# Query projection by own columns, sparse tiles of two heads by 64 queries, inputs of attention loaded ahead, and the FFN norm applied after the products

**Trace summary.** The page is one execution under the profiler, slowest core; times in us unless marked ns, Lnnn a source line. Parts: engine busy times, 40 slices in busy tenths (PEclk is TensorE's granted clock), DMA queues, the critical chain, the costliest instruction groups (busy, mean ns, idle before and its releaser), DMA issues. The chain is left out here.

```text
span 874.0 us, 12870 instructions; the slowest of 8 cores (863.9 to 874.0 us)
## 1 busy us (share of the span) xinstructions
PE 747.8 (86%) x4865; PEld 664.7 (76%) x4865; DVE 486.3 (56%) x892; ACT 406.6 (47%) x684; POOL 264.2 (30%) x302
## 2 busy tenths in 40 slices
PE   2599889999769438778799999999895999999995
PEld 2487778879669425567477789899794999999994
DVE  4532323567884699983889999532235333333332
ACT  4542354435446235556545556566234444443442
POOL 0011135325225413330210000670023555664550
PEclk9899999899989858899899999999696999999998
DMA  8832146673223298110000005000513866665641
GB/s 276 302 111 74 44 141 185 184 196 97 93 63 102 64 211 173 43 24 1 1 19 1 1 1 189 6 1 1 159 42 91 217 176 177 184 163 153 178 134 49
DMA packets 112645, 94.58 MB, mean 108 GB/s; under 512 B 23300, under 2 KB 101444, under 8 KB 112136
## 3 DMA queue, kind: packets, MB, share of 16 engines
q1 hardware_dynamic: 112584, 93.77, 38.7%
HBM read 82.63 MB, written 9.02 MB: 105 GB/s over the span
## 5 line engine op out<-in xcount | busy, mean ns | idle before, releaser
L1774 POOL TENSOR_TENSOR fw_w_lo<-fh_stage,fw_w_hi 128x1024 fp32r<-128x1024 f32 (+1 forms) x38 | 111.8, 2941 | 109.9 <-ACT fw_w_hi L1767 109.9
L57 PE MATMUL ff_bank<-fh_h_hi,fw_w_hi 128*128 128x260 f32 x352 | 100.3, 285 | 10.4 <-PEq L87 10.4
L766 POOL TENSOR_TENSOR pj_xt_lo<-pj_xt,pj_xt_hi 128x1024 fp32r<-128x1024 f32 x17 | 40.4, 2377 | 202.9 <-ACT pj_xt_hi L786 201.3
L59 PE MATMUL ff_bank<-fh_h_hi,fw_w_lo 128*128 128x260 f32 x352 | 100.4, 285 | 0.0
L58 PE MATMUL ff_bank<-fh_h_lo,fw_w_hi 128*128 128x260 f32 x352 | 100.3, 285 | 0.0
L57 PE MATMUL pj_zp<-pj_wk_hi,pj_xt_hi 128*128 128x304 f32 x272 | 88.8, 326 | 0.0
L58 PE MATMUL pj_zp<-pj_wk_lo,pj_xt_hi 128*128 128x304 f32 x272 | 85.8, 315 | 0.0
L59 PE MATMUL pj_zp<-pj_wk_hi,pj_xt_lo 128*128 128x304 f32 x272 | 85.5, 314 | 0.0
L1500 ACT ACTIVATE pre_probt<-at_p_t 128x512 f32<-128x512 f32 x96 | 52.2, 595 | 69.8 <-PE at_p_t L1395 69.5
L1767 ACT ACTIVATE fw_w_hi<-fh_stage 128x2048 fp32r<-128x2048 f32 (+1 forms) x38 | 63.9, 1682 | 31.6 <-PE ff_bank L59 28.7
L57 PEld LDWEIGHTS ff_bank<-fh_h_hi,fw_w_hi 128*128 128x128 f32 x352 | 67.3, 191 | 10.7 <-issue 10.7
(11 more groups left out here) (307 smaller groups left out, 1886.6 us busy)
## 6 DMA issues: line engine op xcount, KB each, us to landing
fh_stage<-in_w_gate SPq DMA_DIRECT2D x22, 512.0 KB, 4.2
fh_stage<-in_w_up SPq DMA_DIRECT2D x22, 512.0 KB, 5.5
fh_stage<-in_w_down SPq DMA_DIRECT2D x16, 704.0 KB, 4.7
pj_xt<-in_xT SPq DMA_DIRECT2D x19, 512.0 KB, 5.4
pj_x<-in_x SPq DMA_DIRECT2D x19, 512.0 KB, 4.0
pj_zf<-in_w_in SPq DMA_DIRECT2D x6, 1012.0 KB, 8.8
wo_raw<-in_w_o SPq DMA_DIRECT2D x8, 512.0 KB, 9.1
out_p_latent<-pj_zf SPq DMA_DIRECT2D x16, 128.0 KB, 3.9
```

Source lines behind the costliest of these rows:

```text
L57: pe.matmul(out, lhs[0], rhs[0], start=start, stop=False)
L59: return pe.matmul(out, lhs[1], rhs[0], start=False, stop=stop)
L766: pool.tensor_tensor(xt_lo[i % 2][:, :, :], xt[i % 2][:, :, :], xt_hi[i % 2][:, :, :].bitcast(F32), ALU.subtract).then_inc(s_lo_pool, 1)
L1774: eng.tensor_tensor(self.w_lo[a][:, at], self.stage[a][:, at], self.w_hi[a][:, at].bitcast(F32), ALU.subtract).then_inc(self.s_wlo[half], 1)
```

**Starting point.**

- time, median of 3 runs: 878.18 us (878.15 to 888.96)
- span of the profiled execution, slowest core: 874.0 us
- spans of the 8 cores: 863.9 to 874.0 us
- PE busy: 747.8 us (86%), 4,865 matmuls
- PE weight load busy: 664.7 us (76%)
- DVE, ACT, POOL busy: 486.3, 406.6, 264.2 us
- mean granted TensorE clock, slowest core: 0.928

**Task.**

```python
D_MODEL, SEQ, DEC_SEQ, PAST_LEN = 1024, 2048, 32, 512      # one prompt, one sample of 32 new frames
CHUNK, D_FF = 64, 2816                                     # 8 heads in group A, 8 (2 of keys) in B, 8 index heads
def layer(x, pos, past, ...):
    h = rms_norm(x, attn_norm)
    q_lat, kv_lat, kr_raw, qb_raw, kb_raw, vb_raw, iq_raw, ik_raw, iw = split(h @ w_in)
    qa = rms_norm(q_lat, q_a_norm) @ w_q_b                 # 8 heads of 64 + 32 (rotated)
    c_kv, k_rope = rms_norm(kv_lat, kv_a_norm), rope(kr_raw)
    qB, kB, iq, ik = partial_rope(...)                     # vB stays as it is
    # cached rows go ahead of the sample's new rows
    o_a = mla_attention(qa, c_kv @ w_kv_b, k_rope)         # dense, causal by chunks of 64
    o_b = indexed_sparse_attention(qB, kB, vB, iq, iw, ik) # softmax over the 256 best scored keys
    x = x + concat(o_a, o_b) @ w_o
    h2 = rms_norm(x, ffn_norm)
    return x + (silu(h2 @ w_gate) * (h2 @ w_up)) @ w_down
# index score of key s for query q: sum over heads of iw[h] * relu(iq[h] . ik[s])
```

**Modification.**

- Query columns: 12 tiles of w_in columns (11 of 128, one of 8) are the weights, and the core's own 260 rows, transposed, move over them; rotations of queries are a product with a permutation and two multiplications, and w_q_b is applied per head. The list of row tiles has 17 entries, keys alone.
- The first two row tiles are multiplied together while the key weights arrive; the query weights are loaded after them.
- The sample attention of each core handles 4 rows (32 partitions of heads by rows, not 2 tiles of 128).
- A query block is two chunks of 64 queries that lie apart. A sparse tile holds two heads of one chunk: per block 4 tiles of the lower chunk, with 512 keys fewer, and 4 of the upper. The choice of keys is copied to both halves by DMA.
- The index scores of block 0 use four buffers for relu, its search steps run in slots 15 and 16 (9 of them, 7 before), and 12 of the 32 index adds of block 1 run on POOL (8 before).
- Latent rows, w_kv_b, the index queries and the bias of block 1 are loaded and split during `project`; the keys of group B are transposed in slots 1 to 4 of attention.
- The FFN's input is multiplied by its gain alone during the output projection; the root mean square is applied to the gate and up products.

```diff
-ITEMS = ["Q"] * OWN + ["S"] + ["K"] * TP
+ITEMS = [0, 1, None] + list(range(2, TP))
+SEARCH_AT = {(15, 1): 5, (16, 0): 4}
+WTILES = ["I0", "I1", "I2", "I3", "L0", "L1", "L2", "W", "B0", "B1", "B2", "B3"]
+WCOLS = [HI if w == "W" else P for w in WTILES]
+FILLS = {2: ["I0", "X", "I1", "i0"], 3: ["I2", "i1", "I3", "i2", "L0"], 4: ["L1", "i3", "L2", "W", "R", "B0"],
+         5: ["B1", "b0", "B2", "b1", "B3", "b2"], 6: ["b3"] + [f"A{h}" for h in range(HA)]}
...
+                elif f in WTILES:
+                    for k in range(KD):
+                        at_ = slice(k * c, (k + 1) * c)
+                        mm = split_products(pe, to[0:c, 0:TOK], (wq_hi[w % 3][:, at_], wq_lo[w % 3][:, at_]),
+                                            (y_hi[:, k, :], y_lo[:, k, :]), k == 0, k == KD - 1)
...
+            def first_products():
+                LAG = 3
+                for k in range(KD + LAG):
+                    if k < KD:
+                        pe.wait_ge(s_whi, k + 1)
+                        pe.wait_ge(s_wlo, k + 1)
+                        both(0, k)
+                    if k >= LAG:
+                        both(1, k - LAG)
...
-                        act.activation(rel[:, q % 2, :], ibank[:, :], ACT.Relu).then_inc(s_relu, 1)
+                        act.activation(rels[q % 4], ibank[:, :], ACT.Relu).then_inc(s_relu, 1)
...
+            def load_attend(part):
+                if part == 0:
+                    block_query(at["q_lo"][1], "iq", 1, s_boot_q)
+                    for g in range(2):
+                        sp.dma_start(at["lat_rows"][g], src).then_inc(s_blat[g], 16)
+                if part == 1:
+                        sp.dma_start(to, io["w_kv"][:, half, :, :]).then_inc(s_boot_w[half], 16)
+                if part == 2:
+                    sp.dma_start(at["rel"][:, :], io["bias"][1, :, :]).then_inc(s_boot_m, 16)
...
 class Segment(Block):
-    def __init__(self, n, sparse):
+    def __init__(self, n, half=None):
         super().__init__(n)
-        self.sparse = sparse
+        self.sparse, self.half, self.H = half is not None, half, HA
+        if self.sparse:
+            self.H = HB // 2
+            self.W -= (1 - half) * 512
+            self.cut()
...
-    by_dve = [q % late.U < late.U - 1 for q in index]
+    by_dve = [q % late.U not in (3,) + (1,) * (q // late.U % 2) for q in index]
-    MASK_SLOT = [1, 23]
+    MASK_SLOT = [1, 20]
+    KB_SLOTS = range(1, 5)
...
+            def spread_rows(n):
+                w = bias_first[n].shape[1]
+                sp.wait_ge(s_mask, n + 1)
+                for half_ in range(2):
+                    sp.dma_start(bias_first[n][half_ * CHUNK:(half_ + 1) * CHUNK, :], chosen[n][0:CHUNK, 0:w]).then_inc(s_first, 16)
+                sp.wait_ge(s_first, 32 * (n + 1))
+                sp.dma_start(chosen[n][0:CHUNK, :], chosen[n][CHUNK:P, :]).then_inc(s_second, 16)
...
 # mix_out: the gain alone, on the way; the serial norm behind the products goes
+                act.activation(head.h_hi[:, d, :], x1[:, d, :], ACT.Copy, scale=g_ffn[:, d:d + 1]).then_inc(s_hhi, 1)
-            act.activation(stat[:, 2, :], stat[:, 1, :], ACT.Sqrt).then_inc(s_rstd, 1)
-            for k in range(KD):
-                act.activation(head.h_hi[:, k, :], h[:, k, :], ACT.Copy).then_inc(s_hhi, 1)
...
 # ffn: the norm on gate and up
+                dve.tensor_tensor(gate[a][:, :], bank[2 * a][:, 0:TOK], stat[:, 2, :], ALU.mult).then_inc(s_gs, 1)
+                dve.tensor_tensor(up[a][:, :], bank[2 * a + 1][:, 0:TOK], stat[:, 2, :], ALU.mult).then_inc(s_us, 1)
```

More of the change, by code:

```diff
@@ L148, in sample_attention @@
[L148 to L156, removed]
+    q_lat = sb("q_lat", [P, 2, R])
@@ L190, in loads @@
             sp.dma_start(kb[0:NEW, last, :], io["s_k"]).then_inc(in_kb, 16)
+        if part == 1:
+            sp.dma_start(qi[:, :, :], heads(scr["iq"], DI)[:, :, own]).then_inc(in_qi, 16)
+            sp.dma_start(iw[:, :], scr["iw_s"]).then_inc(in_iw, 16)
+        if part == 2:
+            for a in range(2):
+                sp.dma_start(w_k[a][0:NOPE, :, :], io["w_kT"][:, 4 * a:4 * a + 4, :]).then_inc(in_wk, 16)
+            sp.dma_start(qa[:, :, :], scr["qa"][:, :, own]).then_inc(in_qa, 16)
@@ L219, in turn, with turn_probs @@
             mm.then_inc(s_turn, 1)
-        def turn_probs(x, to):
+        def turn_probs(x):
             for j, (a, w) in enumerate(BL):
-                mm = pe.transpose(to[0:w, j * P:(j + 1) * P], prob[x][:, a:a + w], ident[:, :])
+                mm = pe.transpose(p_x[0:w, j * R:(j + 1) * R], prob[x][:, a:a + w], ident[0:R, 0:R])
             mm.then_inc(s_turn, 1)
[L226 to L262, removed]
         def sample_piece(j):
@@ L290, in sample_piece @@
                 turn(lambda b: kb[:, b, :], P, p_x)
-            if j == 5:
[L292 to L297, removed]
+            if j == 4:
+                pe.wait_ge(s_qlt, 1)
+                for a, w in HALVES:
+                    pe.matmul(p_s[0:R, a:a + w], qa[NOPE:QK, :, :], ikr_t[DI:DI + ROPE, a:a + w], start=True, stop=False)
+                    for c in range(2):
+                        mm = pe.matmul(p_s[0:R, a:a + w], q_lat[:, c, :], lat_t[:, c, a:a + w], start=False, stop=c == 1)
+                mm.then_inc(s_sa, 1)
@@ L327, in sample_piece @@
-            if j == 17:
-                for g in range(G):
-                    pe.wait_ge(s_exp, G + g + 1)
-                    turn_probs(G + g, p_b[g])
+                turn_probs(0)
+            if j == 6:
+                pe.wait_ge(s_take, 6)
+                for b, (a, w) in enumerate(BL):
+                    mm = pe.matmul(p_s[0:R, 0:KVL], probt[0][0:w, b, :], lat[0:w, b, :], start=b == 0, stop=b == len(BL) - 1)
+                mm.then_inc(s_mix, 1)
+            if j == 7:
+                pe.wait_ge(s_mixed, 1)
+                for c in range(2):
+                    mm = pe.transpose(p_x[:, c * R:(c + 1) * R], mixed[:, c * P:(c + 1) * P], ident[0:R, 0:R])
+                mm.then_inc(s_turn, 1)
@@ new lines, in sample_piece @@
+            if j == 8:
+                pe.wait_ge(s_take, 7)
+                pe.wait_ge(in_wv, 16)
+                for k in range(HA // 2):
+                    for c in range(2):
+                        mm = pe.matmul(p_s[:, k * 2 * MINE:(k + 1) * 2 * MINE], w_v[:, c, k * P:(k + 1) * P],
+                                       mixed_t[:, c, k * 2 * MINE:(k + 1) * 2 * MINE], start=c == 0, stop=c == 1)
+                mm.then_inc(s_oa, 1)
+            if j == 9:
+                pe.wait_ge(in_qb, 32)
+                pe.wait_ge(s_oat, 2)
+                for a, w in HALVES:
+                    mm = pe.matmul(p_s[0:R, a:a + w], qb[:, :, :], kb_t[:, a:a + w], start=True, stop=True)
+                mm.then_inc(s_sb, 1)
@@ L387, in sample_piece @@
-            if j == 17:
-                for g in range(G):
-                    take_probs(9 + g, g, p_b[g])
+                take(6, mixed_t[:, :, :], p_x[:, 0:2 * R])
+            if j == 8:
+                act.wait_ge(s_oa, 1)
+                a_out = p_s[:, 0:HA * MINE].rearrange("p (k x t) -> p k x t", x=2, t=MINE)
+                for x in range(2):
+                    rows = slice(x * VA, (x + 1) * VA)
+                    act.activation(mine[rows, 0:HA // 2, :], a_out[rows, :, x, :], ACT.Copy).then_inc(s_oat, 1)
@@ L504, in share, with rotate @@
     return items[len(items) * slot // slots:len(items) * (slot + 1) // slots]
-def chunks_of(kind):
-    keys = [(0, NKEY // 2), (NKEY // 2, NKEY)]
-    third = (NCOL - NKEY) // 3
-    queries = [(NKEY + a * third, NKEY + (a + 1) * third) for a in range(3)]
-    return {"Q": queries, "K": keys, "S": keys + queries}[kind]
-def rotate(eng, tmp, up, step, src, dst, at, angles, last):
+def rotate(eng, tmp, up, step, heads, angles, last):
     cos, sin = angles
@@ L557, in project @@
+        qa_own = own
+        stage = [z[:, :] for z in zk] + [w[:, 0:NKEY] for w in wstage] + [own_sq[:, c:c + 3, :].rearrange("p a t -> p (a t)")[:, 0:NKEY] for c in (0, 3)]
         S = len(stage)
@@ new lines, in _ @@
+            load_xt(1)
+            for k in range(3, KD):
+                if k == 6:
+                    load_x(0)
+                load_w(k)
+            load_xt(2)
+            sp.dma_start(own[:, :, :], io["x_own_t"]).then_inc(in_own, 16)
+            for src, dst in ((io["g_kv"], g_kv[:, :]), (io["rope16"], rope16[:, :, :, :]), (io["rope32"], rope32[:, :, :, :]),
+                             (io["ident"], ident[:, :])):
+                sp.dma_start(dst, src).then_inc(s_const, 16)
+            load_wq(0)
@@ new lines, in _, with flush @@
+            load_x(1)
+            for src, dst in ((io["perm"], perm[:, :]), (io["turn16"], turn16[:, :, :]), (io["turn32"], turn32[:, :]),
+                             (io["g_q"], g_q[:, :])):
+                sp.dma_start(dst, src).then_inc(in_qconst, 16)
+            load_wq(1)
+            load_wq(2)
+            store_later = [None]
+            def flush():
```

(164 more changed lines are left out.)

1425 lines of the change are left out of this document (733 added, 692 removed).

**Estimate beforehand.** The prediction took the matmul engine to bound nearly every stage; 31 us of work and idle-time terms of 14, 18, 9 and 8 us, less 2 us, made 78 us, so about 800 us, between 770 and 830 us.

**Outcome.** New time over old: 0.921, so faster.

The changed kernel took 809.36 us in the median (807.58 to 828.41), where the kernel before took 878.69 us beside it; the ratio is 0.921, with a 95% interval of 0.920 to 0.923.

The account below looks back on a forecast made before the run.

Parts of the forecast that it names:

- Query columns: In the projection, 216 matmuls of 472 columns (42 us) become 264 of 260 columns (32 us): 10 us less.
- The sample on 4 rows instead of 32: In the sample attention, 4 rows instead of 32 halve its matmuls: about 6 us less.
- Sparse tiles without 512 keys in half of the cases: In sparse attention, 672 matmuls take 87 us; leaving out the last 512 keys in half the cases drops a sixth, 14 us.
- The start: The engine waits 27 us for split query weights; keys first and two row tiles sharing the load bring back about 14.
- The border of projection and attention: The engine stands for 26 of 46 us behind latent rows and splitting; loading those inputs ahead takes back 18 us.
- Adds on POOL and four buffers: Where VectorE leads, index adds moved to POOL and four buffers give some 8 us.
- The FFN norm: The wait of 10.4 us ahead of the FFN goes nearly whole, 9 us.
- The extra copies of the output projection: In the output projection, more and smaller copies cost 2 us back.
- The two multiplications per FFN tile: In the FFN, two more multiplications per tile hide, as VectorE is busy for 62 of 184 us there.

**Why the prediction of about 800 us was right in size, and which of its steps missed.**

The forecast was a sum of work taken from the matmul engine and idle time taken from it, 78 us in all. Measured were 69 us (809.36 us, where the kernel before took 878.69). The main cause is the projection: its last product came 47 us earlier, 243.4 us instead of 290.8 us. Of the rest, 13.5 us come from sparse attention, 13.2 us from the fills (the stretch in which the keys and values of group A are built and the second block's index is scored), 7.7 us from the way to the FFN, and 10.2 us are given back in dense attention.

**The projection, part by part.** Mean over the 8 cores of each profile. A matmul's time is taken from its start to the start of the next one, without the engine's idle time, so that the parts add up to the time of the last product:

| part of the projection | before, us | after, us | change |
|---|---|---|---|
| matmuls of the query columns | 52.4 | 36.0 | -16.4 |
| matmuls of the sample | 32.7 | 22.0 | -10.7 |
| all other matmuls | 155.6 | 154.2 | -1.4 |
| waits for split weights and rows, ahead of key and query products | 28.0 | 13.3 | -14.7 |
| waits at the index scores | 11.7 | 2.8 | -8.9 |
| waits at the sample | 4.5 | 10.7 | +6.2 |
| other waits | 5.9 | 4.9 | -1.0 |

**Work that was priced by count: sparse attention right, the query columns too small, the sample's waits left out.**
- Query columns, forecast 10 us; their matmuls fell by 16 us. The forecast took 0.19 us for a matmul of 472 columns, from a stretch in which as many of 304 columns ran. At full clock two of them start 0.213 us apart; right behind the waits at the start it is 0.39 us, the lower of the two clock levels, and over all 216 it is 0.24 us. The rows, kernel before:

```profile
18.11 0.60 PE L57 MATMUL pj_zp<-pq_wq_hi,pj_xt_hi 128*128 128x472 f32 x1
18.50 0.60 PE L58 MATMUL pj_zp<-pq_wq_lo,pj_xt_hi 128*128 128x472 f32 x1
...
88.12 0.38 PE L57 MATMUL pj_zp<-pq_wq_hi,pj_xt_hi 128*128 128x472 f32 x1
88.34 0.37 PE L58 MATMUL pj_zp<-pq_wq_lo,pj_xt_hi 128*128 128x472 f32 x1
```

  A matmul is shown as 0.38 us long, and the next starts 0.21 us later. A sum of single durations would have booked 88 us for all of them. How much of such work counts was tested with 96 more matmuls in the same slots: they took 11.5 us from start to start, and the last product came 6 to 8 us later.
- The sample on 4 rows instead of 32, forecast 6 us. Its matmuls fell by 11 us, but the waits between them grew by 6 us (a single one of 6.5 us, for ScalarE's exponentials, is new), so 4.5 us are left. With its matmuls issued twice the kernel took 15 us more.
- Sparse tiles without 512 keys in half of the cases, forecast 14 us: the stage fell by 13.5 us (99.0 to 85.5), and with the keys put back it rose by 11.9 us.

**The start: right in size, wrong in mechanism.** The forecast gave 14 us to key weights first and to two row tiles sharing the load. The waits there fell from 27.3 to 13.6 us on the slowest cores, 14 us. But with the second tile multiplied only after the first, the last product came at 242.8 us instead of 243.4: sharing is worth nothing. What is left is that fewer weights are needed: the 608 key columns are split nearly as fast as one tile uses them, where 1,620 columns left waits of 6.8, 1.5 and 2.1 us inside the first tile, and the first matmul starts at 11 us instead of 17. No run put the larger weights back, so this part is read from the traces alone.

**The border of projection and attention: wrong as a step.** The matmul engine idled for 26 of the 46 us from the end of the projection into the first fills, and the forecast took back 18 of them, because latent rows, queries and weights are loaded ahead. They are: the wait of 11.7 us for latent rows and one of 8.7 us for the index queries are gone, and the first index product comes 0.7 us after the first latent row instead of 9.8 us. But the border itself, from the last product to the first latent row, did not shrink (16.3 us before, 18.1 us after): in place of 11.7 us for latent rows the engine waits 11.3 us for VectorE. The change put 9 search steps of 1.76 us there, ahead of the norm of the last row tile; six of them start behind the last product, where two did before. VectorE's instructions, changed kernel (start and length in us):

```profile
241.75 1.20 DVE L88 TENSOR_SCALAR_CACHE_REDUCE pj_hit<-pre_score 128x1024 bf16<-128x1024 f32 x1
...
243.37 1.28 DVE L93 TENSOR_SCALAR_CACHE_REDUCE pj_hit<-pre_score,pre_bits 128x1024 bf16<-128x1024 f32 x1
...
245.13 1.28 DVE L93 TENSOR_SCALAR_CACHE_REDUCE pj_hit<-pre_score,pre_bits 128x1024 bf16<-128x1024 f32 x1
...
255.69 1.28 DVE L93 TENSOR_SCALAR_CACHE_REDUCE pj_hit<-pre_score,pre_bits 128x1024 bf16<-128x1024 f32 x1
...
257.71 0.98 DVE L1151 SCALAR_TENSOR_TENSOR pj_zk<-pj_zk,pj_stats,pj_g_kv 128x256 f32<-128x256 f32 x2
```

The last product is at 246.5 us, and the last key tile can only be turned when L1151 is done, at 258.7. With eight of the steps moved into the fills the border fell by 9.4 us and the fills grew by 9.2 us: VectorE carries both stretches (90 of 97 us busy in the fills), so where its steps stand decides which stretch shows the idle time, not how much there is. Border and fills together fell by 11.4 us. In the fills VectorE has the same 90 us of work as before, in 97 us instead of 111. How much of that comes from the loads and how much from the transposes of the keys of group B, which left this stretch, was not separated.

The Trainium skill (Perfetto Trace Analysis, Optimization Strategies) says that where the matmul engine idles behind other engines, those engines are the ones to speed up. The rows here agree: at the border the granted clock was 0.60 and VectorE did 12.1 us of work to the matmul engine's 1.3.

**Dense attention: not foreseen.** The forecast had no term for the transposes of the keys of group B, which left the fills for slots 1 to 4 of dense attention. The dense slots went from 101.1 to 111.3 us in the median and to 114.7 us on the slowest core; without these transposes and their copies they took 100.0 us on every core. That is 11 us for 5.5 us of VectorE's work, 3.9 us of ScalarE's and 16 transposes: each turn is handed from the matmul engine to ScalarE to VectorE and back through one PSUM bank, the matmul engine stands behind it (5.9 us on the slowest core) and goes on at a lower clock, 0.97 where it was 1.00 without them. So against the 13.2 us that the fills gained stand 10.2 us that were paid here.

**Adds on POOL and four buffers: mis-sized.** Twelve instead of eight adds of index scores went to POOL, and relu got four buffers. The forecast gave them 8 us together. With 8 instead of 12 adds on POOL the fills took 96.0 instead of 96.8 us, so the moved adds are worth nothing: 2.33 us on POOL replace 0.77 us on VectorE, and with 12 adds on POOL VectorE's own took 1.00 us in the mean, with 8 only 0.80 us. The Trainium skill (GPSIMD Engine Reference, Engine selection) puts elementwise work with two inputs on VectorE, as about twice as slow on GpSimd; the rows here give 1.29 against 0.77 us for one such instruction, 1.7 times, and POOL needs two of them. Four buffers are in the projection alone, where the matmul engine's wait for relu ahead of the index scores went from 8.1 to 2.8 us, 5 us by that row; another wait of 3.7 us, for split index keys, went as well. Neither was tested by itself.

**The FFN norm: right, but for its price.** 9 us were forecast and the wait ahead of the FFN's first product went from 10.4 to 0.8 us, the stretch by 7.7 us. The extra copies of the output projection cost 1.0 us, 2 were forecast. The two multiplications per FFN tile were to hide; the stretch from the first FFN product to the end takes 207.1 to 207.3 us on the eight cores, where it took 205.6 to 206.2, so some 1.3 us were lost there. No run undid this part.

**What kept the sum near.** In part luck. Border and fills gave 11 us where 18 and the adds' part of 8 stood, some 10 us less, and another 10 us were lost in the dense slots. Against them stood a projection that gave 12 us more than its four terms (10 + 6 + 14 and 5 of the 8 for buffers, 35 us, against 47), of which 6 us are query columns that were priced too low.

**What to carry to other kernels.**

Price pipelined matmuls by the spacing of their starts, in the stretch and at the clock in which they ran: the keys that sparse attention leaves out, priced in their own stretch, held within 1 us, while the query columns, priced in a mixed stretch at full clock, were 6 us too low. Work that goes can leave waits in its place: the sample lost 11 us of matmuls and gained 6 us of waits. An idle gap between two stages has to be assigned to the engine that is busy in it before a prefetch is credited with it: here 12 us of VectorE's work stood behind the loads. And work that is moved out of a stage with waits into a stage that is full costs there again, with its handovers: 5.5 us of VectorE's work cost 11 us in the dense slots.

**What the runs showed of the hardware.**

- Short handovers cost more than their wait: with the group B turns in the dense slots the matmul engine idled 8.1 us instead of 2.4, and the granted clock was 0.97 instead of 1.00, on core 2 of either run.
- Behind idle time the matmul engine starts at the lower clock level: after 16.8 us of waiting two matmuls of 472 columns start 0.39 us apart, later 0.21 us. The waits at the start so made the matmuls behind them dearer too.
- VectorE's index adds took 1.00 us in the mean with 12 adds on POOL in the same stretch and 0.80 us with 8.
- Some stages repeat within 0.1 us from core to core and run to run (sparse slots 85.5 or 85.6 us on every core with a clock of 0.94 or more, in every kernel here that left them alone). Others do not: the dense slots took 111.2 to 115.2 us on the cores of one run, and the projection's end differs by up to 8 us from core to core (238.7 to 247.1 us in one run). So effects of a few us are better read from a stage than from the total.
